# Second mixtures of experts: gate and up features dealt to the partitions in eights, down rows in pairs

### Which function is being tuned?

```python
def hier_moe(h, wg, bg, we, be, w_gate, w_up, w_down):
    ...
    gl = (t @ wg + bg).astype(jnp.float32)          # one group for each token
    _, gsel = lax.top_k(gl, 1)
    ...
    tv, ti = lax.top_k(el_g, MOE_TOPK)              # experts inside the group
    ...
    a = jax.nn.silu(jnp.einsum('td,edf->tef', t, w_gate)) * jnp.einsum('td,edf->tef', t, w_up)
    y = jnp.einsum('tef,efd->td', a * comb[:, :, None].astype(a.dtype), w_down)

def second_block(x, c, ...):
    for l in range(DEPTH):                          # DEPTH = 2
        ...
        h = rms_norm(x, norm2_g[l]) * (1.0 + sc2) + sh2
        x = x + g2 * hier_moe(h, ...)
    return rms_norm(x, final_g)
```

### What was edited?

The features of the gate and up weights are dealt to the partitions in eights: partition p holds features 8p to 8p+7 of an expert, which is one run of 8 KB in HBM, where it was two runs of 4 KB. The tokens' features are dealt accordingly by the copy to `xn_tok`, and so is the shift, for which four small products with a 128x32 matrix become eight that add up, with windows of a wider 0/1 matrix; the table of constants grows from 36 to 248 columns for it. Down rows are taken in pairs, 8 KB a run, so the hidden columns that a transpose takes are every second one of 256. The first mixture had such columns already.

```diff
--- before.py
+++ after.py
@@ -74,7 +74,7 @@
 
 NCMP_PAD = 16
 NCONST = _lay(ident=P, causal=P, cos=T, sin=T, cmpmask=TC * NCMP_PAD,
-              cmprow=TC, before8=64, before4=16, fold=P // 4, rowhalf=2, quads=P // 4, of_quad=4)
+              cmprow=TC, before8=64, before4=16, fold=P // 4, rowhalf=2, eights=P + 7 * P // 8, of_eight=8)
 
 
 
@@ -97,7 +97,7 @@
 
 
 GROUP_CAP = 3 * QP
-DEAL = 4
+DEAL = 8
 GROUP_CAPS = [GROUP_CAP, GROUP_CAP, HP, HP]
 GROUP_AT = [sum(GROUP_CAPS[:g]) for g in range(EG)]
 GROUP_SLOTS = sum(GROUP_CAPS)
@@ -118,8 +118,8 @@
     put("ident", np.eye(P))
     put("causal", np.where(p[None, :] <= p[:, None], 0.0, NEG))
     put("fold", p[:, None] % (P // 4) == np.arange(P // 4)[None, :])
-    put("quads", p[:, None] // DEAL == np.arange(P // 4)[None, :])
-    put("of_quad", p[:, None] % DEAL == np.arange(DEAL)[None, :])
+    put("eights", p[:, None] // DEAL + 7 * P // 8 == np.arange(P + 7 * P // 8)[None, :])
+    put("of_eight", p[:, None] % DEAL == np.arange(DEAL)[None, :])
     put("rowhalf", p[:, None] // NCMP_PAD % 2 == np.arange(2)[None, :])
     half = ROPE // 2
     inv = (np.float32(THETA) ** (-np.arange(0, ROPE, 2, dtype=np.float32) / np.float32(ROPE))).astype(np.float32)
@@ -345,7 +345,7 @@
         comb_by = kT[:, 7, 224:224 + TC * EPG].rearrange("p (c n) -> p c n", c=TC)
         order_f = kT[:, 7, 128:128 + E1 + 1]
 
-        shift_parts = rt[:, 4:6].rearrange("p i c n -> p (i c n)").rearrange("p (b l k r) -> p b l k r", b=4, l=2, r=DEAL)
+        shift_parts = rt[:, 2:6].rearrange("p i c n -> p (i c n)").rearrange("p (k l r) -> p k l r", l=2, r=DEAL)
         raw_shifted = att[:, 0:KD * (T + 2)].rearrange("p (k t) -> p k t", k=KD)
 
         def flat(i, g, n):
@@ -531,7 +531,7 @@
 
         def dealt(x, e):
 
-            return x[:, :, e, :].rearrange("p (k r) n -> p k (r n)", r=DEAL)
+            return x[:, :, e, :].rearrange("p r n -> p (r n)")
 
         def eblk(b):
 
@@ -722,7 +722,7 @@
             x.buffer = len(chunks) % 2
             x.two_before = chunks[-2] if len(chunks) > 1 else None
             x.c = len(st.steps)
-            x.columns = [slice(j * P, (j + 1) * P) for j in range(HC)]
+            x.columns = [slice(j // 2 * 2 * P + j % 2, (j // 2 + 1) * 2 * P, 2) for j in range(HC)]
             chunks.append(x)
             st.steps.append(x)
             return x
@@ -757,8 +757,6 @@
                 x.up_part = count(up_parted, 1) if d == N1 // 2 and not paired else None
                 banks = ROUND_BANKS[d % 2]
                 x.c = [chunk(st) for _ in range(2 if d < N1 // 2 else 1)]
-                for c in x.c:
-                    c.columns = [slice(j // 2 * 2 * P + j % 2, (j // 2 + 1) * 2 * P, 2) for j in range(HC)]
                 x.n = len(x.c)
                 x.ks = KD // (2 * x.n)
                 x.gate_up = [block(*gate_up(d, q, x)) for q in range(2 * x.n)]
@@ -1066,10 +1064,12 @@
             r.order = count(order_ready, 1)
             down_rows = A["moe_w_down_2"][l].rearrange("e f d -> (e f) d")\
                 .rearrange("(g n k p) d -> g n p k d", g=EG, n=2, p=P)
+            down_pairs = A["moe_w_down_2"][l].rearrange("e f d -> (e f) d")\
+                .rearrange("(g n k p r) d -> g n p k (r d)", g=EG, n=2, p=P, r=2)
             st.loads = []
 
             def by_group(W):
-                return W[l].rearrange("(g e) (k p r) n -> g e p k (r n)", e=EPG, p=P, r=DEAL)
+                return W[l].rearrange("(g e) (p r) n -> g e p (r n)", e=EPG, p=P, r=DEAL)
 
             def pair(W, n):
 
@@ -1082,7 +1082,8 @@
 
             def down_rows_of(g, x, last_y=None):
 
-                x.down = block(lambda b: lambda e: (rblk(b), down_rows[e, x.c - 2 * g.i]))
+                x.down = block(lambda b: lambda e: (slot_data(b).rearrange("p (k n) -> p k n", n=2 * D),
+                                                    down_pairs[e, x.c - 2 * g.i]))
                 x.down.group = g.i
                 x.used = [(bank_full[last_y.b], last_y.n) if last_y else (hid_used, count(hid_used, 1) + 1)]
                 x.used += [(tile_down[j], count(tile_down[j], 1) + 1) for j in range(1 if g.paired else 3)]
@@ -2424,9 +2425,10 @@
             pe_linear(r[2], xn, None)
             pe.wait_ge(lam_ready, 1)
             ps = open_bank(ev2.lam_fill)
-            for b in range(4):
-                nc.tensor.matmul(ps[b * QP:(b + 1) * QP, 8:8 + 2 * KD], con("quads"),
-                                 shift_parts[:, b].rearrange("p l k r -> p (l k r)"), start=True, stop=True)
+            for k in range(KD):
+                at = (KD - 1 - k) * P // KD
+                nc.tensor.matmul(ps[:, 8:8 + 2 * KD], con("eights")[:, at:at + P],
+                                 shift_parts[:, k].rearrange("p l r -> p (l r)"), start=k == 0, stop=k == KD - 1)
             nc.tensor.matmul(ps[:, 0:2], ones[0:1, :], lam[0:1, 6:8], start=True, stop=True)\
                 .then_inc(bank_full[ev2.lam_fill.b], 1)
             pe_linear(r[3], xn, None)
@@ -2798,9 +2800,8 @@
                     to = xn_tok[:, i // 2, i % 2 * 512:(i % 2 + 1) * 512]
                     act.wait_ge(root_ready, of.root + 1)
                     if deal:
-                        dealt_to = xn_tok[:, i // 2, :].rearrange("q (k r p) -> q k p r", r=DEAL, p=P)
-                        features = [slice(0, KD // DEAL // 2), slice(KD // DEAL // 2, KD // DEAL)][i % 2]
-                        nc.scalar.activation(dealt_to[:, features], full(f).rearrange("q (k p r) -> q k p r", r=DEAL, p=P),
+                        dealt_to = xn_tok[:, i // 2, :].rearrange("q (r p) -> q p r", p=P)
+                        nc.scalar.activation(dealt_to[:, i % 2 * HP:(i % 2 + 1) * HP], full(f).rearrange("q (p r) -> q p r", r=DEAL),
                                              ACT.Copy, scale=roots[:, 1, i // 2:i // 2 + 1]).then_inc(xtok_ready, 1)
                     else:
                         nc.scalar.activation(to, full(f), ACT.Copy, scale=roots[:, 1, i // 2:i // 2 + 1]).then_inc(xtok_ready, 1)
@@ -3934,10 +3935,8 @@
             ada_scales(0)
             ada_scales(1)
             for l in range(2):
-                for k in range(KD // DEAL):
-                    step(nc.vector.tensor_tensor(shift_parts[:, :, l, k, :],
-                                                 mod[:, l, 3, k * DEAL:(k + 1) * DEAL].unsqueeze(2).to_broadcast([P, 4, DEAL]),
-                                                 con("of_quad").unsqueeze(1).to_broadcast([P, 4, DEAL]), ALU.mult))
+                step(nc.vector.tensor_tensor(shift_parts[:, :, l, :], mod[:, l, 3, :].unsqueeze(2).to_broadcast([P, KD, DEAL]),
+                                             con("of_eight").unsqueeze(1).to_broadcast([P, KD, DEAL]), ALU.mult))
             after(steps[0])
             g = col("final_norm", 0, KD)
             chain(nc.vector.tensor_tensor(twin_scale, scol[:, 0, 0, :], g, ALU.mult))
```

### What does the profiler show before the change?

How to read it: one execution, slowest core, us unless ns; L and a number is a source line. 1 busy time by engine, 2 the same in 40 slices (tenths; PEclk the granted TensorE clock), 3 DMA queues, 4 the chain that set the end, 5 groups by cost and what they waited for, 6 DMA issues and landing times.

```text
span 2240.8 us, 32234 instructions
## 1 busy us (share of the span) xinstructions
PE 2175.8 (97%) x13626; PEld 1261.3 (56%) x13626; DVE 719.9 (32%) x1613; ACT 375.4 (17%) x789; POOL 1.2 (0%) x9
## 2 busy tenths in 40 slices
PE   7999999999999999999999999999998999989998
PEld 6867888888588334333333333333667435857433
DVE  4585221239958201010101100110433312454212
ACT  2102100010212111011110011111213311153312
POOL 0000000000000000000000000000000000000000
PEclk9999999999999999999999999999999999999999
DMA  9698255394359899999999999999800697920696
GB/s 335 225 368 311 76 202 211 113 309 158 115 182 347 314 389 383 407 411 409 410 402 409 413 409 412 410 410 410 311 1 1 273 409 299 258 81 1 262 408 255
DMA packets 217901, 644.58 MB, mean 288 GB/s; under 512 B 14715, under 2 KB 34705, under 8 KB 203409
## 3 DMA queue, kind: packets, MB, share of 16 engines
q1 hardware_dynamic: 215100, 638.16, 74.9%
q10 hardware_dynamic: 2645, 4.21, 0.6%
HBM read 641.29 MB, written 1.05 MB: 287 GB/s over the span
## 4 chain that ended last, share of the span: by engine, by line
PE 85%; DVE 6%; DMA 3%; SPq 2%; ACT 2%; issue 1%; ACTq 0%; DVEq 0%
PE bank L1820 20%; PE bank L1441 18%; PE bank L1969 10%; PE bank L1743 7%; PE bank L1865 4%; PE bank L1757 3%; PE bank L1503 3%; DVE att L3895 3%; PE bank L1919 3%; PE bank L1857 2%; SPq L1336 2%; PE bank L2038 1%; PE bank L1456 1%; PE bank L1932 1%; DVE att L3497 1%; DMA ring<-od_moe_gu 1%
## 5 line engine op out<-in xcount | busy, mean ns | idle before, releaser
L1820 PE MATMUL bank<-ring,xn 128*32 128x512 f32 (+1 forms) x3424 | 441.6, 593 | 0.8 <-DMA ring<-od_moe_gu 0.8
L1441 PE MATMUL bank<-xn,ring 128*128 128x256 f32 x1664 | 368.4, 383 | 0.8 <-ACT xn L2959 0.8
L1441 PEld LDWEIGHTS bank<-xn,ring 128*128 128x128 f32 x1664 | 318.9, 192 | 45.9 <-issue 2.1
L1820 PEld LDWEIGHTS bank<-ring,xn 128*32 128x32 f32 (+1 forms) x3424 | 133.1, 114 | 283.6 <-issue 281.6
L1969 PE MATMUL bank<-ring,att 128*32 128x512 f32 x1824 | 201.0, 593 | 1.3 <-ACT att L2737 1.3
L3412 DVE TENSOR_TENSOR sq<-att,bank 32x512 f32<-32x512 f32 (+1 forms) x65 | 44.6, 686 | 392.9 <-ACT att L2748 391.5
L1743 PE MATMUL bank<-xn,ring 128*128 128x256 f32 x640 | 138.9, 379 | 0.0
L1969 PEld LDWEIGHTS bank<-ring,att 128*32 128x32 f32 x1824 | 59.0, 110 | 135.0 <-issue 135.0
L1743 PEld LDWEIGHTS bank<-xn,ring 128*128 128x128 f32 x640 | 121.6, 190 | 16.5
L2748 ACT ACTIVATE att<-bank 64x512 f32<-64x512 f32 (+1 forms) x115 | 67.7, 589 | 349.2 <-PE bank L1820 284.2
L2737 ACT COPY att<-bank 128x384 f32<-128x384 f32 (+1 forms) x72 | 31.4, 436 | 485.3 <-PE bank L1955 333.6
(11 more groups left out here) (438 smaller groups left out, 2127.9 us busy)
## 6 DMA issues: line engine op xcount, KB each, us to landing
ring<-od_moe_gu SPq DMA_DIRECT2D x196, 1024.0 KB, 15.4
ring<-od_moe_down SPq DMA_DIRECT2D x49, 2048.0 KB, 16.6
ring<-ada_w SPq DMA_DIRECT2D x24, 2048.0 KB, 8.3
ring<-moe_w_gate SPq DMA_DIRECT2D x32, 1024.0 KB, 18.0
ring<-moe_w_up SPq DMA_DIRECT2D x32, 1024.0 KB, 17.2
ring<-moe_w_down SPq DMA_DIRECT2D x16, 2048.0 KB, 20.9
z<-od_moe_gu SPq DMA_DIRECT2D x28, 1024.0 KB, 13.5
ring<-ev_w_in SPq DMA_DIRECT2D x10, 2048.0 KB, 19.4
```

The source lines that it names most:

```text
L1441: mm = nc.tensor.matmul(ps[:, c * T:(c + 1) * T], kblk(b)[:, k, u * T + c * P:u * T + (c + 1) * P], x[:, k, :], start=k == 0, stop=k == KD ...
L1820: mm = nc.tensor.matmul(PSB[r.fill.b][j * w:(j + 1) * w, :], xn[:, k, st.at + at:st.at + at + w], rows_[:, half, c * WBLK:(c + 1) * WBLK], ...
```

### How long did it take before?

| | |
|---|---|
| time, median of 3 runs | 2239.95 us (2238.36 to 2241.13) |
| profiled execution, its own time | 2242.49 us |
| its span in the profile | 2240.8 us |
| TensorE (PE) busy | 2175.8 us, 97% |
| VectorE (DVE) busy | 719.9 us, 32% |
| ScalarE (ACT) busy | 375.4 us, 17% |
| moved by DMA | 644.58 MB, mean 288 GB/s |
| chain that ended last | PE 85%, DVE 6%, DMA 3% |
| gate loads of the second mixtures | 32 of 1024 KB, 18.0 us from issue to landing (median) |
| up loads | 32 of 1024 KB, 17.2 us |
| down loads | 16 of 2048 KB, 20.9 us |

### What did the forecast say?

The prediction took TensorE, not the transfers, to set the time. Transposes +3.0 us, shift products +0.5 us and earlier first blocks -0.5 us gave +3.0 us, so 2243.0 us, range 2238.5 to 2246.5 us.

### What happened to the run time?

The kernel needs nearly the same time, 0.20% more.

The changed kernel takes 2245.43 us (median of 12 runs, 2241.01 to 2251.01) against 2241.11 us for the kernel before, measured beside it (12 runs, 2238.36 to 2242.95). The ratio is 1.0020 with a 95% interval of 1.0013 to 1.0028: 4.3 us slower, 2.9 to 6.3 us by the interval. Measured a second time beside its variants it came out at 2244.72 us, ratio 1.0017 (1.0008 to 1.0026). The execution that was profiled took 2244.12 us, with a span of 2242.4 us.

What follows compares the result with a forecast made beforehand.

Steps and rivals of the forecast that it cites:

- the transposes read every second column: Second mixtures, hidden rows: strided transposes cost 37 ns more with 96 rows, 57 ns with 64; 3.0 us in all.
- the shift products: Dealing the shift: four small products become eight, about 1 us more if nothing hides them; likely case 0.5 us.
- the transfer rate: Weight transfers of the second mixtures: no visible gain in rate expected from 8 KB runs, against 409 GB/s before.
- The first blocks of a layer: Start of each second-mixture layer: earlier landing of four megabytes gives back at most 2.3 us, likely about 0.5 us.
- The way in which 2247 us was feared: Second mixtures: strided weight loads cost more than matmul records show, token copy delays gather; near 2247 us; slower: 0.25.
- The dealt copy of the tokens: Ahead of the first product: its eight-way scatter could delay the gather, part of the way to near 2247 us.
- The longer table of constants: Constants for the shift products: claimed to lie off the path, with no term in the sum.
- VectorE's small steps: VectorE: two fewer small steps per layer, claimed to lie off the path, with no term in the sum.

### Why the forecast of a small loss was right, and where its terms were off

**The outcome.** The changed kernel took 2245.43 us against 2241.11 us before, 1.0020 (1.0013 to 1.0028). The forecast was 2243.0 us with a range of 2238.5 to 2246.5 us: three microseconds more, on account of work added on a saturated TensorE and with little to be had from faster transfers. The sign and the mechanism held; the size was 1.3 us short, and the level another 1.2 us, since the forecast started from 2239.95 us, the median of 3 runs, and 12 runs gave 2241.11 us.

**Main cause: the transposes read every second column.** That is 3.2 us of the pieces that the traces show, out of a measured 4.3 us. With down rows in pairs, a transpose takes columns 0, 2, 4, ... of the hidden rows, or 1, 3, 5, ..., as its stationary operand, the one that is loaded into TensorE ahead of the product. In the trace a weight load of 96x128 rose from 141 to 217 ns and one of 64x128 from 138 to 212 ns, and four transposes in the chain of waits from 0.48 to 0.65 us and from 0.39 to 0.62 us. Each layer has four groups of four of each kind: 4 x 0.17 + 4 x 0.23 = 1.6 us, 3.2 us in two layers. The forecast said 3.0 us, read from the transposes of the first mixture, which already had that stride (283 and 280 ns against 246 and 223 ns). The decisive run kept every fast transfer and let VectorE write even and odd columns apart, so that the transposes read contiguous columns: 2241.55 us against 2244.72 us for the changed kernel on the same chip. The two ratios to the kernel before are 1.0003 (0.9994 to 1.0012) and 1.0017 (1.0008 to 1.0026); their intervals overlap, but the means lie 2.8 us apart (1.0 to 4.7 us, our estimate), the 3.2 us between the medians is what the chain gives, the stretch from the first transposes to the scatter fell from 102.56 to 100.95 us in both layers, and the weight loads are back at 141 and 138 ns:

```profile
L1846 PEld LDWEIGHTS bank<-const,sq x16: 135/138/142, 1850.4 to 1883.6; 64*128 64x128 f32 x16
L1846 PE MATMUL bank<-const,sq x16: 221/222/272, 1850.4 to 1883.6; 64*128 64x64 f32 x16
```

The Trainium skill, page "SBUF — State Buffer", section "Door 1: The DMA port swizzle", puts cachelines of 16 bytes into SBUF and says that one can stride for free over 4 float32. By that rule a step of two float32 would cost the weight load nothing; these traces show 76 ns more for each load of 96 rows (217 - 141) and 74 ns for each load of 64 rows (212 - 138), so for this operand the measurement decides against it.

With the down rows in pairs alone, and gate and up still dealt in fours, the kernel took 1.4 us more (ratio 1.0002, up to 1.0011) where 3.2 us were expected, although its trace is 1.4 us longer in each layer. A difference of 3 us in the total is at the edge of what these runs resolve, and the clock is the reason that the traces show. The first 160 matmul records of a second mixture took 17.3 to 20.3 us in different profiles, and from 1660 to 1700 us the mean granted clock was 0.96 in one profile of the changed kernel and 1.00 in the other.

How much of the 4 us is clock can be estimated. Among runs of one kernel, one whose mean granted clock was lower by 0.001 took about 1.2 us longer (a straight line through 48 runs of four kernels on one chip). The changed kernel had 0.9890 on average there, the kernel before 0.9904, and the one with contiguous transposes 0.9897. By that estimate about 2 us of the difference to either kernel are left at an equal clock (1 to 3 us), and the rest went with the lower clock. Whether the change lowers the clock, or these executions drew a lower one, no run here decides. At an equal clock too, the kernel with the contiguous transposes is the faster one.

**The step that was mis-sized: the shift products.** The shift of the norm is dealt by eight products of 128 stationary columns in place of four of 32. The forecast took 0.5 us, half of an estimated 1 us, on the ground that something might hide them. The chain shows 0.50 us between the large products around them before and 2.00 us after: 1.5 us, and nothing hides it. The reading under the estimate was off: the four products were put at 1.5 us, as eight records of 193 ns one after another, but these overlap. All start at 1632.7 us, and the chain has 0.19 us for them, 24 ns a record. Twice as many of them would have added 0.2 us. The eight wider ones have 1.69 us for 16 records, 106 ns a record, at the same 16 moving columns, and their weight loads took 192 ns where they took 107 ns. So the 1.5 us is the price of what is new in them, most likely the weight load of 128 columns in place of 32. No run changed the width alone; the eight also add up in one place, which the four did not.

The Trainium skill, page "TensorE: Matmul & The Clock Gate", section "LDWEIGHTS (loading the stationary operand)", has the load's time go by the number of columns and not of rows. The trace agrees in part: four times the columns came with four times the spacing (106 and 24 ns), and loads of 96 and 64 rows at 128 columns each took 141 and 138 ns; but those of 128 rows, in the close row of shift products, took 192 ns.

With the shift products done four times over, the kernel took 2257.14 us, about 12 us more for three sets. In its trace the stretch of these products and of the 64 matmuls behind them is 10.2 us longer. Half of that is work (3 x 1.7 us); the other half came with the clock, whose granted mean fell from 1.00 ahead of them to 0.69 during them.

**The step that failed without harm: the transfer rate.** The forecast saw no gain in rate from longer runs, because the first mixture with its down rows in 8 KB runs showed 410 GB/s as the second did with 409. There two thirds of the bytes still came in 4 KB runs. With all of them in runs of 8 KB the second mixtures received 420 GB/s, 2.7% more, with gate and up alone in eights 417, with the down rows alone in pairs 413. The conclusion for the time stood, since TensorE was busy 59.4 of 60 us before and after: SyncE only waited longer for a free slot (31.1 us before and 88.5 us after behind the gate and up products).

**The first blocks of a layer** are the one place where a transfer ends the wait. The forecast took 0.5 us for both layers, at most 2.3 us. The last transfer's piece in the chain went from 11.21 and 11.18 us in the two layers to 10.78 us in the first and, in the second profile of the changed kernel, to 10.71 and 10.84 us: about 0.4 us a layer, 0.8 us in all. This gain is not firm: with the shift products done four times over and the same loads, the pieces took 12.24 and 12.35 us, and why stays open.

**The sum** of the pieces is 3.2 + 1.5 - 0.8 = +3.9 us, beside 4.3 us and 3.8 us (0.0017 x 2241 us) measured. Since the share of the clock is open, an agreement that close can be luck in part. The down rows in pairs alone gave +1.4 us, gate and up in eights alone +1.6 us. The way in which 2247 us was feared had two halves. The weight loads did grow by the stride, but the chain paid 3.2 us for it where the matmul records had given 3.0. The dealt copy of the tokens was not slower by its wider scatter: it took 1124 ns before and 1122 ns after. The longer table of constants left no trace in the time: the shift products began not later but 1.4 us earlier in the first profile (1631.37 for 1632.73 us) and 0.3 us earlier in the second. VectorE's small steps became two fewer in all, not two fewer a layer.

### What carries over to other kernels?

When TensorE is the limit, count what a new layout does to its operands before counting what it does for the transfers: a stride on a stationary operand and a few small products cost more here than 2.7% of transfer rate gave. If a layout needs a permutation, put it on an engine with time to spare: VectorE read its operands with a step of two at no cost and gave 3.2 us back. Even so that kernel only came back to the kernel before (2241.55 us, ratio 1.0003): longer runs had nothing to give where TensorE sets the time. Don't add up the records of small products, which overlap; read their piece in the chain, and look at the width of their weight load and at the clock behind them.

### What did the runs show of the hardware that was not expected?

- Runs of 8 KB in place of 4 KB raised the rate of a full queue from 409 to 420 GB/s, and a 1 MB load of the gate weights took 333 ns of SyncE's time to issue (median) where it took 1576 ns in the kernel before.
- A row of 32 products of 16 moving columns (64 records), with TensorE busy all the time, brought the granted clock from 1.00 to 0.69 over 10 us, and the 64 matmuls behind them took 15.77 us in place of 14.01 us.
- The first four megabytes of a layer took 10.7 to 10.8 us in the chain of the changed kernel, and 12.2 to 12.4 us in the kernel with four sets of shift products, whose loads are the same. They took 12.3 to 12.4 us as well with the runs cut to 4 KB in two interleaved halves, a kernel that took 2250.76 us, ratio 1.0041 (1.0028 to 1.0055). TensorE waited 4.3 and 4.7 us for them. What delays them, and what the rest of the 4 KB kernel's loss is, stays open.
